# Output projection of a token mixer: split fp32r products replaced by plain float32 products

## The diff under test

The output projection takes each weight unit as it landed in the ring and the mixer's transposed outputs as float32, and makes one product where there were three. ScalarE no longer rounds the units 12 to 15 to their high parts, and VectorE no longer makes the low parts of these units and of the transposed outputs. ScalarE copies the transposed outputs from PSUM to `xT` instead of `xT_r`. The waits of the expert loads on the slots that held high and low parts end with the input projection.

```diff
@@ loads of the experts' first turn
                 elif slot in HIGH_SLOT:
-                    sp.wait_ge(unit_used, max(u + 1 for u in range(MIX_UNITS) if high_slot(u) == slot))
+                    sp.wait_ge(unit_used, max(u + 1 for u in range(W_IN_UNITS) if high_slot(u) == slot))
                 elif slot == LOW_SLOT:
-                    sp.wait_ge(unit_used, MIX_UNITS)
+                    sp.wait_ge(unit_used, W_IN_UNITS)
@@ TensorE, project_out
-                pe.wait_ge(w_low, u + 1)
-                pe.wait_ge(oT_low, n + 1)
+                pe.wait_ge(landed[MIX_SLOT[u]], mix_landed(u))
+                pe.wait_ge(oT_ready, n + 1)
...
-                            last = mm_split(acc[t][h][:, :], [o[:, k, P * t:P * (t + 1)] for o in (xT_r, xT_low_r)],
-                                            [slot_r[slot][:, cols] for slot in (high_slot(u), MIX_SLOT[u])],
-                                            False, k == KD - 1)
+                            last = mm(acc[t][h][:, :], xT[:, k, P * t:P * (t + 1)], ring[:, MIX_SLOT[u], cols],
+                                      start=False, stop=k == KD - 1)
...
@@ TensorE, before the transposes
-            pe.wait_ge(oT_low, 1)
+            pe.wait_ge(oT_ready, 1)
             transpose_output(1, bank[6])
             project_out(0)
-            pe.wait_ge(oT_low, 2)
+            pe.wait_ge(oT_ready, 2)
@@ ScalarE
-            high_part(12)
...
-            def high_output(n, src):
+            def copy_output(n, src):
                 act.wait_ge(oT_psum, n + 1)
-                copy(xT_r[:, 2 * n:2 * n + 2, :].rearrange("p k n -> p (k n)"), src).then_inc(oT_high, 1)
+                copy(xT[:, 2 * n:2 * n + 2, :].rearrange("p k n -> p (k n)"), src).then_inc(oT_ready, 1)
...
             both_exponentials(0)
             copy_projection(10)
-            high_part(13)
             both_exponentials(1)
             copy_projection(11)
-            high_part(14)
             square_values(0)
...
             both_exponentials(3)
-            high_part(15)
@@ VectorE
             softmax(0)
-            low_part(12)
             copy_weights(0)
             softmax(1)
-            low_part(13)
             copy_weights(1)
...
-            low_output(0, bank[6][:, :])
             copy_values(1)
-            low_output(1, bank[6][:, :])
...
             normalize(0)
-            low_part(14)
-            low_part(15)
             copy_weights(3)
-            low_output(2, bank[4][:, :])
             copy_values(3)
             normalize(2)
-            low_output(3, bank[5][:, :])
```

More of the change, by code:

```diff
@@ L344, in build @@
         gla_out_ready, diff_out_ready = sem("gla_out_ready"), sem("diff_out_ready")
-        oT_psum, oT_high, oT_low = sem("oT_psum"), sem("oT_high"), sem("oT_low")
+        oT_psum, oT_ready = sem("oT_psum"), sem("oT_ready")
         T_psum, T_act, T_dve = sem("T_psum"), sem("T_act"), sem("T_dve")
@@ L1040, in _ @@
             copy_projection(10)
-            high_part(13)
             both_exponentials(1)
             copy_projection(11)
-            high_part(14)
             square_values(0)
             both_exponentials(2)
-            high_output(0, bank[6][:, :])
+            copy_output(0, bank[6][:, :])
             square_values(1)
-            high_output(1, bank[6][:, :])
+            copy_output(1, bank[6][:, :])
             both_exponentials(3)
-            high_part(15)
             fn(rstd_h[:, :, 4:6], sumsq[:, :, 4:6], ACT.Sqrt, scale=1.0 / P, bias=eps_rms).then_inc(sd_ready, 1)
             square_values(2)
-            high_output(2, bank[4][:, :])
+            copy_output(2, bank[4][:, :])
             square_values(3)
             fn(rstd_h[:, :, 6:8], sumsq[:, :, 6:8], ACT.Sqrt, scale=1.0 / P, bias=eps_rms).then_inc(sd_ready, 1)
-            high_output(3, bank[5][:, :])
+            copy_output(3, bank[5][:, :])
             def deviations(i, tiles):
@@ L1253, in copy_values @@
                               bank[7][:, 0:2 * P].rearrange("p (t n) -> p t n", t=NT)).then_inc(pv_copied, 1)
[L1255 to L1259, removed]
             def softmax(head):
```

## What the kernel has to compute

```python
for layer in range(2):
    if layer == 0:
        h = x @ w_in[0]                       # 1024 -> 3104 columns
        o_gla = gla_mixer(...)                # gated linear attention, 512 columns
        o_diff = diff_mixer(...)              # differential attention, 4 heads, 512 columns
        mix = jnp.concatenate([o_gla, o_diff], axis=-1) @ w_out_mix[0]      # 1024 x 1024
    else:
        mix = pool_mixer(x, w_pool[0], pool_scale[0])
    x = layer_norm(ALPHA * x + mix, ...)
    x = layer_norm(ALPHA * x + grouped_moe(x, w_router, router_bias, w_gate, w_up, w_down), ...)
```

## The kernel as it stood

| what | value |
|---|---|
| time, median of 3 runs | 1129.96 us |
| profiled execution, its own time | 1130.45 us |
| its span | 1128.6 us |
| TensorE busy (PE) | 1044.0 us, 93% |
| VectorE busy (DVE) | 259.0 us, 23% |
| ScalarE busy (ACT) | 141.9 us, 13% |
| HBM read | 429.08 MB, 381 GB/s over the span |
| expert products (line 814), busy | 680.5 us in 3072 records |
| split products (lines 540 to 542) of 512 columns | 96 records, first start 128.48 us, last 157.07 us |
| first expert product | about 182 us |

### Its profile

How to read it: one execution, slowest core, us unless ns; L and a number is a source line. 1 busy time by engine, 2 the same in 40 slices (tenths; PEclk the granted TensorE clock), 3 DMA queues, 4 the chain that set the end, 5 groups by cost and what they waited for, 6 DMA issues and landing times.

```text
span 1128.6 us, 12689 instructions
## 1 busy us (share of the span) xinstructions
PE 1044.0 (93%) x5134; PEld 459.6 (41%) x5134; DVE 259.0 (23%) x567; ACT 141.9 (13%) x256; POOL 11.4 (1%) x26
## 2 busy tenths in 40 slices
PE   6999989999999999999899689999999999999995
PEld 5998764333333333333323453333333333333331
DVE  3565853111111111111101641111111111111114
ACT  3645520000000000000001011000000000000001
POOL 1000000000000000000000000000000000000000
PEclk8999989999999999999999869999999999999998
DMA  9836695999999999999999989999999999999994
GB/s 283 282 134 235 229 370 197 422 421 420 421 422 422 421 421 421 421 421 422 420 420 415 416 346 407 420 420 421 422 421 421 421 421 421 421 421 422 421 421 172
DMA packets 74578, 431.06 MB, mean 382 GB/s; under 512 B 7997, under 2 KB 21613, under 8 KB 25362
## 3 DMA queue, kind: packets, MB, share of 16 engines
q1 hardware_dynamic: 72818, 424.32, 92.2%
q0 software_dynamic: 1696, 5.85, 1.6%
HBM read 429.08 MB, written 1.06 MB: 381 GB/s over the span
## 4 chain that ended last, share of the span: by engine, by line
PE 72%; DMA 18%; DVE 7%; issue 2%; ACT 1%; SPq 1%; DVEq 0%; POOL 0%; POOLq 0%
PE bank L814 48%; DMA ring<-w_up_dram 17%; PE bank L521 4%; PE bank L796 4%; PE bank L846 4%; PE bank L540 2%; PE bank L542 2%; PE bank L541 2%; DVE xT L1434 1%; PE bank L859 1%; PE bank L535 1%; DVE slot_r L1125 1%; DMA ring<-w_in_dram 1%; DVE small L1314 1%; DVE x_sb L1320 0%
## 5 line engine op out<-in xcount | busy, mean ns | idle before, releaser
L814 PE MATMUL bank<-ring,arena 128*64 128x512 f32 x2048 | 453.7, 597 | 13.2 <-DMA ring<-w_up_dram 11.3
L814 PEld LDWEIGHTS bank<-ring,arena 128*64 128x64 f32 x2048 | 143.3, 137 | 318.6 <-issue 289.0
L814 PE MATMUL bank<-ring,xT 128*64 128x512 f32 x1024 | 226.8, 595 | 0.0
L1428 DVE TENSOR_TENSOR xT<-xT,bank 128x512 f32<-128x512 f32 x32 | 22.0, 687 | 497.9 <-PE bank L814 497.9
L814 PEld LDWEIGHTS bank<-ring,xT 128*64 128x64 f32 x1024 | 71.0, 137 | 132.9 <-issue 126.0
L846 PE MATMUL bank<-xT,arena 64*128 64x512 f32 x256 | 63.6, 615 | 28.7 <-DVE xT L1434 28.7
L1086 ACT ACTIVATE xT<-bank 128x512 f32<-128x512 f32 x32 | 19.1, 597 | 493.9 <-PE bank L814 493.9
L922 ACT ACTIVATE arena<-bank 128x512 f32<-128x512 f32 (+2 forms) x67 | 33.0, 492 | 323.8 <-PE bank L796 287.5
L1434 DVE COPY xT<-bank 128x512 f32<-128x512 f32 x32 | 22.1, 692 | 213.0 <-PE bank L814 213.0
L796 PE MATMUL bank<-x_sb,arena 128*64 128x512 f32 x272 | 64.2, 593 | 0.7 <-DVE arena L1381 0.7
L846 PEld LDWEIGHTS bank<-xT,arena 64*128 64x128 f32 x256 | 22.0, 186 | 71.9 <-DVE xT L1434 56.9
(11 more groups left out here) (187 smaller groups left out, 632.8 us busy)
## 6 DMA issues: line engine op xcount, KB each, us to landing
ring<-w_gate_dram SPq DMA_DIRECT2D x128, 1024.0 KB, 26.0
ring<-w_up_dram SPq DMA_DIRECT2D x128, 1024.0 KB, 26.0
ring<-w_down_dram SPq DMA_DIRECT2D x128, 1024.0 KB, 26.0
ring<-w_in_dram SPq DMA_DIRECT2D x12, 1024.0 KB, 11.0
ring<-w_out_mix_dram SPq DMA_DIRECT2D x4, 1024.0 KB, 5.0
ln_par<-ln_g_dram POOLq DMA_DIRECT2D x4, 512.0 KB, 6.6
ln_par<-ln_b_dram POOLq DMA_DIRECT2D x4, 512.0 KB, 7.4
x_sb<-x_dram SPq DMA_DIRECT2D x2, 512.0 KB, 4.3
```

What stands on the lines that cost most here:

```text
L814: last = mm(dst[SLOTS * h:SLOTS * (h + 1), :], lhs[:, k % 4, SLOTS * (k // 4):SLOTS * (k // 4 + 1)], ring[:, slot, D * kk + HALF * h:D * k ...
L1428: v.tensor_tensor(hidden, silu_g, bank[5][:, :], ALU.mult).then_inc(h_ready, 1)
```

## Measured

Run time stayed within half a per cent, up by 0.23%.

The changed kernel took 1132.46 us (median of 12 runs, 1128.72 to 1134.49), the kernel before 1129.99 us beside it (12 runs, 1127.96 to 1132.51). The ratio is 1.0023, with a 95% interval of 1.0013 to 1.0032: slower by 1.5 to 3.6 us. The profiled execution of the changed kernel took 1132.7 us, with a span of 1130.8 us.

The account below looks back on a forecast made before the run. TensorE's work in the output projection was taken to set the experts' start: +4.8 us for plain products, less 0.7, 0.7 and 0.6 us of waits, is +2.8 us; less 0.4 us for the clock, +2.4 us, so 1132.4 us, range 1129.5 to 1135.2 us.

Parts of the forecast that it names:

- TensorE's price of a plain float32 product: Output projection: one plain product costs 0.17 us more than three fp32r ones, 0.86 against 0.69 us; 28 count, +4.8 us.
- 0.7 us for the first low output: Output projection: VectorE's subtraction for the first output (0.70 us) ends right ahead of TensorE's transposes; its removal gives -0.7 us.
- 0.6 us ahead of the last transposes: End of the output projection: the wait ahead of the last transposes disappears under the longer products, -0.6 us.
- The second term: Copy of head 3's weights: two low parts of 4.40 us stand ahead, only some 0.7 us was idle TensorE time.
- A later end of the mixer: From projection to experts: ring full, DMA idle, so a shift of the mixer's end goes one to one into whole time.
- The clock: After the mixer: a later projection end and shorter pause before the router may delay TensorE's fall to half clock, -0.4 us.
- The way to the other side: Router: clock fall avoided or mostly delayed, transposes and products lose some 4 us, time 1128.5 us; faster by over 0.3%: 0.05.

## Review

### Why the prediction was right, and which terms were off

The output projection took one plain float32 product in place of three fp32r ones, and the kernel became slower, 1129.99 to 1132.46 us, ratio 1.0023 (1.0013 to 1.0032). The forecast was 1132.4 us.

**The main cause is TensorE's price of a plain float32 product.** One of 512 columns takes 0.86 us at full clock (a unit's 8 go from 126.54 to 133.41 us), three fp32r ones 3 x 0.23 = 0.69 us. The forecast was +4.8 us for the 28 of 32 that stand ahead of the first tile's layer norm; in the two traces their rows are together 4.5 us longer. With plain products and every part of the split still made, that layer norm started 3.65 us later than in the kernel before (both counted from the first score product of head 1, as are all such differences below), and the kernel took 1132.54 us, ratio 1.0022 (1.0012 to 1.0032). So the products alone make the whole slowdown; the rest of the 4.5 us covers waits that TensorE had before. The Trainium skill, "FP8 and Floating Point Precision", section "TensorE Precision Notes", says that true FP32 goes through the array in four passes, high and low by high and low; the Trainium skill, "TensorE: Matmul & The Clock Gate", Part 1, puts back-to-back products of 512 columns at 215.7 ns each at full clock. The trace agrees: 0.86 us is four of these, and the split version, which leaves out low by low, makes three at 0.23 us.

**The parts that VectorE and ScalarE no longer make were nearly all hidden.** The forecast gave back 2.0 us of some 18 us of their work: 0.7 us for the first low output, 0.7 us for the low parts ahead of the copy of head 3's weights, 0.6 us ahead of the last transposes. In the traces these came to 0.71, 0.55 and 0.49 us. The total of 2.0 us was met because of 0.22 us that the forecast did not have: the low part of the first of the four weight units had held up the transposes of head 1's weights. The second term has two causes, of which the forecast named one. Without the parts the wait for the copy of head 3's weights fell from 1.42 to 0.78 us. With plain products and all parts still made it fell to 0.78 us too, since the longer products cover it; the 0.55 and the 0.49 us both came back there. Leaving the parts out on top of that was worth only 0.92 us at the layer norm and 0.80 us at the experts. With the parts alone left out and the three products kept, the layer norm started 1.54 us earlier and the time was 1127.53 us, ratio 0.998 (0.997 to 0.9989). The chain of waits before went through four low parts of 2.29 us, and whoever had added them up would have forecast 9 us. They lay on that chain beside TensorE's row of products, which was almost as long; what came back stayed below the idle times of TensorE in the profile (0.58, 0.79, 1.42 and 0.36 us, 3.15 us together). Taken together, +4.8 and -2.0 us gave +2.8 us for the start of the layer norm, and the trace has +2.73 us.

**A later end of the mixer goes one to one into the experts' start.** With eight products of tile 0 issued twice, the experts started 6.96 us later than in the changed kernel, for 8 x 0.86 = 6.9 us. The median rose by 5.9 us to 1138.4 us (4 runs, ratio to the kernel before 1.006 to 1.0093), so most or all of it reaches the whole time. The DMA stood idle ahead of the experts, in this run as in the others, and moved data again only when the first expert product had started, so its idle time didn't absorb the later start.

**The clock was the step that was mis-sized.** The forecast said that the fall of TensorE's clock to its half level (0.50, 1.2 GHz) would be put off a little, for 0.4 us. It was put off by 4.8 us, from 160.5 to 165.3 us, and brought 0.57 us (+2.73 us at the layer norm, +2.16 us at the experts). That 0.57 us lies near 0.4 us is partly luck: the fall moved much further than a little, and most of what that gave was lost again. The first tile's router products ran at full clock, 1.96 us in place of 3.60 us, but the second tile waited for VectorE's layer norm, and the end of the stretch at half clock moved later too, from 174.1 to 175.6 us. In the kernel before, two more products in the pause behind the projection moved the fall to 165.5 us in the same way, and the experts started only 0.47 us earlier. The way to the other side that the forecast named, a fall mostly delayed that gives 4 us back, thus did come about as to the fall, and failed as to the 4 us. The Trainium skill, "TensorE: Matmul & The Clock Gate", Part 1, lists a half level for an idle TensorE and a full level for a busy one. The traces show just 1.00 and 0.50 beside windows in which it changed, and here it fell, in every run, during the router's transposes and small products with pauses of up to 0.9 us between them.

The sum of the traces at the experts' start, +2.16 us, and the measured ratio (1.5 to 3.6 us) agree. The two profiles as wholes differ by 2.2 us, but not by the change alone: the changed one was 1.09 us ahead before the first altered instruction, and fell about 1 us behind later, in stages that are the same. The kernels without parts and with the two products gained about 1.5 us more in the median than at their experts' start, and why stays open. An unchanged router stage of the second layer took 46.2 and 46.4 us in their profiles and 47.4 us in that of the kernel before, but also 46.1 us with plain products and all parts, whose median gained nothing.

### What to carry to other kernels

Before a split of float32 operands is given up, compare on TensorE alone: here one plain product cost 0.86 us and three fp32r ones 0.69 us, so the split was worth its work as long as other engines did that work beside TensorE. What work taken off those engines can bring is estimated from TensorE's idle times that end on them (here 3.15 us, of which 1.5 us came back when they alone lost it), not from the length of their rows on the chain of waits (here 9 us). And two savings can be the same wait: here the longer products alone already brought 1.0 of the 2.0 us that came back, and the missing parts the other 0.9 us.

### What the runs showed of the hardware

Two products that nobody reads, 1.9 us of TensorE's pause, kept its clock at full for 5 us longer (to 165.5 us), and the kernel before fell from 1130.23 to 1128.32 us (ratio 0.9981, 0.9968 to 0.9994), with 0.47 us of that at the experts' start. From the end of the products of 512 columns to the fall it took 3.0 and 3.7 us in the two kernels where TensorE then paused for 2.04 us, and 5.1 to 6.1 us in the four where the pause was 1.32 us or none. The stretch at half clock didn't go away in any run. It lasted 13.6 us in the two kernels with the early fall and 10.2 to 10.3 us in the four with the late one, and then lay over other products. The same two lengths stand in the unchanged router stage of the second layer: 13.6 to 13.7 us where that stage took 47.4 or 47.5 us (the kernel before, the changed one, the one with eight products twice), 10.2 to 10.3 us where it took 46.1 to 46.4 us (the other three).
